# 32x32 triangular blocks inverted through powers of their 8x8 diagonal blocks, masks on GpSimd, and scaled values written by ScalarE

## The diff under test

The diagonal 8x8 blocks `B` of each 32x32 block of `NA` are cut out under a mask. Their inverse is (1+B)(1+B^2)(1+B^4), as B^8 is zero. The rest of the 32x32 block, `R`, is joined to it in the same manner, since it is nilpotent over four blocks. That makes six steps, S1 to S6, each with 24 products (6 heads, 4 quarters); in S2 and S5 one weight multiplies two blocks side by side (64 columns). The joins of quarters and halves stay. The masks (eight operations of 32 partitions per chunk) go to GpSimd, and so do the four copies of the diagonal blocks into `Um`. The identity blocks by ScalarE and the first level's product with the identity go away. `values` moves from two VectorE multiplications per chunk to six ScalarE copies with a scale. Semaphores of a step are kept per chunk position; orders of instructions on all engines are redrawn, the loads of `g_raw` wait for the state products of chunk 5 as well, and after the scan the two small powers on GpSimd come ahead of its two splits of gate weights.

```diff
 PE
-            def level_x(cc, lv):
-                    if lv < Q_LEVELS:
-                        for q in range(NQ):
-                            r = quarter(q)
-                            last = block(b, Q * q, Q * h, A[r, h, r],
-                                         T[r, h, :] if lv else ident_q[r, :])
-            def level_y(cc, lv):
-                            last = block(b, Q * q, YC + Q * h, U[r, h, :], X[r, h, :])
+            def step(cc, st):
+                A, T, U, S, B = NA[p], Tq[p], Uq[p], Xq[p], Bq[p]
+                if st == S4:
+                    pe.wait_ge(*masked(cc, 1))
+                pe.wait_ge(*ready(cc, st))
+                for h in range(HEADS):
+                    for q in range(NQ):
+                        r = quarter(q)
+                        w = {S2: U[r, h, :], S4: A[r, h, r]}.get(st, S[r, h, :])
+                        if st in (S2, S5):
+                            out, x = pair_of(cc)[r, :, h, :], B[r, :, h, :]
+                        else:
+                            out, x = ps[r, b, Q * h:Q * h + Q], (U if st == S6 else T)[r, h, :]
+                        last = t_.matmul(out, w, x, start=True, stop=True)
...
 VectorE
-            def new_blocks(cc, lv, src):
-                masked(T, lv, src).then_inc(s_t, 1)
-                v.transpose(flat(U), flat(T)).then_inc(s_u, 1)
-            def values(cc):
-                    v.tensor_tensor(heads(Vb[cc % RING], gr), grp3(5 + 2 * gr), bc(irk[:, cc, :], gr),
-                                    ALU.mult).then_inc(s_vb, 1)
+            def blocks_start(cc):
+                dve.wait_ge(*masked(cc, 0))
+                v.transpose(flat(T), flat(Xq[p])).then_inc(s_t[POS[cc]], 1)
+                v.tensor_tensor(Bq[p][:, 1], T[:, :, :], ident_q..., ALU.add)
+            def blocks_step(cc, step):
+                if step == S1:
+                    flip(U, B[:, 0]...).then_inc(s_t[POS[cc]], 1)
+                elif step == S2:
+                    v.tensor_tensor(T, B[:, 1], second, ALU.add)
+                    flip(S, b).then_inc(s_t[POS[cc]], 1)
+                elif step == S3:
+                    v.tensor_tensor(T, T, first, ALU.add).then_inc(s_t[POS[cc]], 1)
+                    flip(B[:, 1], flat(Tq[p]))
+                elif step == S4:
+                    flip(B[:, 0], flat(Xq[p])).then_inc(s_t[POS[cc]], 1)
+                elif step == S5:
+                    v.tensor_tensor(U, B[:, 1], second, ALU.add)
+                    flip(S, b).then_inc(s_t[POS[cc]], 1)
+                elif step == S6:
+                    ch.link(v.tensor_tensor(U, U, first, ALU.add))
+                    flip(T, flat(Uq[p])).then_inc(s_t[POS[cc]], 1)
...
 ScalarE
-                for q in range(2):
-                    a.activation(Th[p][quarter(q), :, quarter(q)], Tq[p][quarter(q), :, :],
-                                 ACT.Copy)
-                for q in range(NQ):
-                    last = a.activation(Um[cc % RING][quarter(q), :, quarter(q)],
-                                        Uq[p][quarter(q), :, :], ACT.Copy)
+            def half_diagonal(cc):
+                for q in range(2):
+                    last = a.activation(Th[POS[cc]][quarter(q), :, quarter(q)],
+                                        Tq[POS[cc]][quarter(q), :, :], ACT.Copy)
+            def values(cc):
+                for gr in range(2):
+                    act.wait_ge(s_vtr, 2 * cc + gr + 1)
+                    for n in range(G3):
+                        last = a.activation(Vb[cc % RING][:, h, :],
+                                            ps[:, 5 + 2 * gr, n * P:(n + 1) * P], ACT.Copy,
+                                            scale=irk[:, cc, h:h + 1])
...
 GpSimd
+            def masked_blocks(cc, dst, m, step):
+                for q in range(NQ):
+                    src = NA[POS[cc]][r, :, r]
+                    g.tensor_tensor(src if dst is None else dst[r, :, :], src,
+                                    m[r, :].unsqueeze(1).to_broadcast([Q, HEADS, Q]),
+                                    ALU.mult).then_inc(s_msk, 1)
+            def diagonal(cc):
+                for q in range(NQ):
+                    g.tensor_copy(Um[cc % RING][quarter(q), :, quarter(q)],
+                                  Uq[POS[cc]][quarter(q), :, :]).then_inc(s_um, 1)
...
+            blocks_of_8(0)
+            decay(1)
             decay_weights(2)
-            decay(1)
             w_lo_sub(NM + 1)
+            rk_tri(2)
+            blocks_of_8(1)
+            decay(2)
+            blocks_of_8(2)
+            for cc in BATCHES[0]:
+                blocks_between(cc)
...
 after the scan, GpSimd
+            for gr in range(2):
+                pool.wait_ge(s_oms, gr + 1)
+                g.tensor_tensor(oc[:, 1, r], oc[:, 0, r], mhalf[:, r], ALU.pow).then_inc(s_ort, 1)
+            pool.wait_ge(s_y6, 2)
             for h in range(G_POOL):
...
-                if h == 0:
-                    for gr in range(2):
-                        pool.wait_ge(s_oms, gr + 1)
-                        g.tensor_tensor(oc[:, 1, r], oc[:, 0, r], mhalf[:, r],
-                                        ALU.pow).then_inc(s_ort, 1)
-                    pool.wait_ge(s_y6, 2)
```

More of the change, by code:

```diff
@@ L42 @@
 NQ = P // Q
[L43 to L44 removed]
+B8 = 8
+QW = HEADS * Q
+S1, S2, S3, S4, S5, S6, X5, Y5, X6, Y6 = range(10)
+P2_COPY, M_COPY, X5_COPY, X6_COPY = range(4)
 YC = 2 * P
@@ L169, in build_program @@
     ones = small("ones", [P])
-    lmask = small("lmask", [Q_LEVELS, Q], BF16)
+    m8 = small("m8", [Q])
+    moff = small("moff", [Q])
     ident_q = small("ident_q", [Q])
@@ L491, in in_order, with product, copied, ready @@
             return steps * batch[0] + step * len(batch) + POS[cc] + 1
[L493 to L503, removed]
+        def product(cc, step):
+            return s_xmm[POS[cc]], (Y6 + 1) * BATCH[cc] + step + 1
+        def copied(cc, step):
+            return s_xc, in_order(cc, step, X6_COPY + 1)
+        def ready(cc, step):
+            return s_t[POS[cc]], (S6 + 2) * BATCH[cc] + step + 1
+        def masked(cc, step):
+            return s_msk, NQ * in_order(cc, step, 2)
         def drained(kind, cc, gr):
@@ L773, in _ @@
             decay_weights(4)
+            pool.wait_ge(s_slg, 5)
+            for cc in BATCHES[0]:
+                diagonal(cc)
             rk_tri(4)
@@ L777, in _ @@
             rk_tri(5)
+            pool.wait_ge(s_proj, NS)
+            g.memset(Sm[:, :, :], 0.0).then_inc(s_s, 2)
             decay(5)
-            pool.wait_ge(s_proj, NS)
+            pool.wait_ge(s_e, 2 * 6)
+            for cc in BATCHES[1]:
+                blocks_of_8(cc)
             for n in range(NB, RING):
                 g.memset(Um[n][:, :, :], 0.0).then_inc(s_zero, 1)
-            g.memset(Sm[:, :, :], 0.0).then_inc(s_s, 2)
+            pool.wait_ge(s_zero, RING)
+            for cc in BATCHES[1]:
+                blocks_between(cc)
             decay_weights(6)
+            rk_tri(6)
             pool.wait_ge(s_pms, 1)
             g.tensor_tensor(pstat[:, 2:3], pstat[:, 1:2], mhalf[:, 0:1], ALU.pow).then_inc(s_prt, 1)
[L787 to L791, removed]
+            decay(6)
+            decay_weights(7)
+            rk_tri(7)
+            for cc in BATCHES[1]:
+                diagonal(cc)
+            decay(7)
+            pool.wait_ge(s_e, 2 * NCH)
+            for cc in BATCHES[2]:
+                blocks_of_8(cc)
+            for cc in BATCHES[2]:
+                blocks_between(cc)
+            for cc in BATCHES[2]:
+                diagonal(cc)
             def d_lo_sub(j):
@@ L1445, in levels_t @@
-            def levels_t(batch, lv):
+            def blocks_start(cc):
+                p = POS[cc]
+                T = Tq[p]
+                dve.wait_ge(*masked(cc, 0))
+                if cc >= NB:
+                    dve.wait_ge(s_um, NQ * (before_in(cc) + 1))
+                    dve.wait_ge(s_th, before_in(cc) + 1)
+                v.transpose(flat(T), flat(Xq[p])).then_inc(s_t[POS[cc]], 1)
+                dve.wait_ge(*ready(cc, 0))
+                v.tensor_tensor(Bq[p][:, 1], T[:, :, :], ident_q[:, :].unsqueeze(1).to_broadcast(
+                    [P, HEADS, Q]), ALU.add)
@@ new lines, in quarters_joined, with halves_joined @@
+            def quarters_joined(cc):
+                U, p, b = Um[cc % RING], POS[cc], by_q(ps[:, bank(cc), YC:])
+                dve.wait_ge(*product(cc, Y5))
+                dve.wait_ge(s_zero, min(cc + 1, RING))
+                v.tensor_copy(Th[p][quarter(1), :, quarter(0)], b[quarter(1)])
+                for q in (0, 2):
+                    last = v.tensor_copy(U[quarter(q), :, quarter(q + 1)], b[quarter(q)])
+                last.then_inc(s_uh, 1)
+            def halves_joined(cc):
+                dve.wait_ge(*product(cc, Y6))
+                v.tensor_copy(Um[cc % RING][0:P // 2, :, P // 2:],
+                              by_q(ps[:, bank(cc), :], 2 * Q)[0:P // 2]).then_inc(s_uf, 1)
@@ L1446, in levels_t, with each @@
```

(123 more changed lines are left out.)

273 lines of the change are left out of this document (103 added, 170 removed).

## The computation

```python
lower = jnp.where(strict, jnp.einsum('bhnid,bhnjd->bhnij', kb, k) * decay, 0.0)
rhs = jnp.concatenate([v * beta[..., None], kb * jnp.exp(g)[..., None]], axis=-1)
sol = lax.linalg.triangular_solve(eye + lower, rhs, left_side=True, lower=True,
                                  unit_diagonal=True)
u, w = sol[..., :Dv], sol[..., Dv:]
def step(state, inp):
    v_new = u_c - jnp.einsum('bhik,bhkv->bhiv', w_c, state)
    o_c = ...
    state = (state * jnp.exp(g_last)[..., None]
             + jnp.einsum('bhik,bhiv->bhkv', k_c * jnp.exp(g_last - g_c)[..., None], v_new))
```

## Where the time went without the edit

| what | value |
|---|---|
| time, median of 3 | 609.19 us (608.45 to 617.26) |
| the profiled execution's own time | 602.57 us |
| its span on the slowest core | 601.0 us |
| TensorE products busy | 512.0 us (85%), 6321 |
| VectorE busy | 357.5 us (59%), 583 |
| GpSimd busy | 248.6 us (41%), 144 |
| ScalarE busy | 221.1 us (37%), 319 |
| granted TensorE clock, 300 to 320, 320 to 340, 340 to 360 us | 0.76, 0.50, 0.77 of full |
| DMA share, 300 to 440 us | 0.00 to 0.16 |

### One profiled run, no edit

How to read it: one execution, slowest core, us unless ns; L and a number is a source line. 1 busy time by engine, 2 the same in 40 slices (tenths; PEclk the granted TensorE clock), 3 DMA queues, 4 the chain that set the end, 5 groups by cost and what they waited for, 6 DMA issues and landing times.

```text
span 601.0 us, 15474 instructions; the slowest of 8 cores (591.4 to 601.0 us)
## 1 busy us (share of the span) xinstructions
PE 512.0 (85%) x6321; PEld 424.4 (71%) x6321; DVE 357.5 (59%) x583; ACT 221.1 (37%) x319; POOL 248.6 (41%) x144
## 2 busy tenths in 40 slices
PE   0989999999899996987697977888889679999983
PEld 0568678887677775886596876788777247787762
DVE  2588449568848787147356445556455359965643
ACT  4355241441420430531228012251144038566661
POOL 8864541330730667692522501300005700745572
PEclk9999979999799997867876679878999899999998
DMA  8989235245627762011000000000159847799930
GB/s 229 341 281 275 91 102 139 80 137 175 212 104 215 231 219 70 2 48 39 5 4 2 2 4 4 5 2 3 50 170 311 280 176 280 257 324 343 351 126 35
DMA packets 18377, 86.00 MB, mean 143 GB/s; under 512 B 2116, under 2 KB 2820, under 8 KB 13060
## 3 DMA queue, kind: packets, MB, share of 16 engines
q1 hardware_dynamic: 17312, 83.43, 42.0%
q10 hardware_dynamic: 772, 1.51, 0.8%
q0 software_dynamic: 224, 0.08, 0.1%
HBM read 84.49 MB, written 0.52 MB: 141 GB/s over the span
## 4 chain that ended last, share of the span: by engine, by line
PE 53%; issue 12%; POOL 10%; DMA 10%; DVE 9%; ACT 5%; SPq 0%; DVEq 0%; POOLq 0%; ACTq 0%
PE ps L1933 10%; PE ps L1857 10%; PE ps L1752 10%; DMA w_raw<-w_in 7%; PE ps L1798 4%; PE ps L2175 3%; PE ps L1718 2%; POOL d_lo L795 2%; POOL w_lo L699 2%; DMA g_raw<-w_gu 2%; PE ps L2135 2%; PE ps L1909 2%; DVE g_lo L1605 2%; PE ps L2202 2%; PE ps L2180 1%
## 5 line engine op out<-in xcount | busy, mean ns | idle before, releaser
L699 POOL TENSOR_TENSOR w_lo<-w_raw,w_hi 128x1024 fp32r<-128x1024 f32 x26 | 68.1, 2628 | 113.7 <-ACT w_hi L849 113.7
L795 POOL TENSOR_TENSOR d_lo<-d_raw,d_hi 128x2048 fp32r<-128x2048 f32 x11 | 56.0, 5100 | 112.9 <-ACT d_hi L969 112.9
L1605 DVE TENSOR_TENSOR g_lo<-g_raw,g_hi 128x2048 fp32r<-128x2048 f32 x20 | 55.5, 2804 | 21.1 <-ACT g_hi L964 21.1
L849 ACT ACTIVATE w_hi<-w_raw 128x1024 fp32r<-128x1024 f32 x26 | 27.4, 1057 | 97.4 <-DMA w_raw<-w_in 97.2
L1752 PE MATMUL ps<-hn_hi,w_lo 128*128 128x512 f32 x160 | 54.9, 425 | 1.9 <-POOL w_lo L699 1.9
L1752 PE MATMUL ps<-hn_lo,w_hi 128*128 128x512 f32 x160 | 51.7, 405 | 0.0
L1752 PE MATMUL ps<-hn_hi,w_hi 128*128 128x512 f32 x160 | 50.8, 399 | 0.0
L1257 DVE SCALAR_TENSOR_TENSOR ada_acc<-ada_w,cols,ada_acc 128x1024 f32<-128x1024 f32 x28 | 44.8, 1599 | 6.5 <-DMA ada_w<-w_ada 3.8
L1188 DVE SCALAR_TENSOR_TENSOR acc<-ps,cols,acc 128x1023 f32<-128x1023 f32 (+2 forms) x36 | 46.1, 1281 | 3.8
L964 ACT ACTIVATE g_hi<-g_raw 128x2048 fp32r<-128x2048 f32 x20 | 37.9, 1915 | 20.2 <-DMA g_raw<-w_gu 20.2
L732 POOL TENSOR_TENSOR Em<-Em,rkt 128x384 f32<-128x384 f32 x16 | 15.6, 998 | 71.0 <-ACT Em L898 71.0
(11 more groups left out here) (269 smaller groups left out, 1179.9 us busy)
## 6 DMA issues: line engine op xcount, KB each, us to landing
g_raw<-w_gu SPq DMA_DIRECT2D x22, 1024.0 KB, 11.3
ada_w<-w_ada SPq DMA_DIRECT2D x32, 512.0 KB, 5.0
w_raw<-w_in SPq DMA_DIRECT2D x26, 512.0 KB, 7.6
d_raw<-w_down SPq DMA_DIRECT2D x11, 1024.0 KB, 7.9
ada_mw<-w_adam SPq DMA_DIRECT2D x8, 1024.0 KB, 13.5
hn_f<-x_t SPq DMA_DIRECT2D x8, 512.0 KB, 10.4
wo<-w_out SPq DMA_DIRECT2D x1, 4096.0 KB, 16.0
gate_m<-b_ada ACTq DMA_DIRECT2D x1, 512.0 KB, 5.1
```

Source lines behind the costliest of these rows:

```text
L699: g.tensor_tensor(w_lo[slot(t)][:, :, :], w_raw[slot(t)][:, :, :], w_hi[slot(t)][:, :, :].bitcast(F32), ALU.subtract).then_inc(s_wlo, 1)
L795: g.tensor_tensor(d_lo[j % DS][:, :, :], d_raw[j % DS][:, :, :], d_hi[j % DS][:, :, :].bitcast(F32), ALU.subtract).then_inc(s_dlo, 1)
L849: a.activation(w_hi[slot(t)][:, :, :], w_raw[slot(t)][:, :, :], ACT.Copy).then_inc(s_whi, 1)
L1605: v.tensor_tensor(g_lo[h % GS][:, :, :], g_raw[h % GS][:, :, :], g_hi[h % GS][:, :, :].bitcast(F32), ALU.subtract).then_inc(s_glo, 1)
```

## On the chip

The edit saved 4.2% of the run time.

The changed kernel takes 582.74 us in the median (580.16 to 597.94), against 608.82 us for the kernel before. The ratio is 0.9581, with a 95% interval of 0.9502 to 0.9659: 4.2% faster, or some 26 us where about 15 were forecast. In some executions of every kernel here one die has a lower granted clock and the time is some per cent longer; a median or a range is of all executions, a ratio and its interval of the others alone. The profiled execution took 583.36 us, its slowest core (7) spans 581.8 us.

A forecast was written before the change was run, and what follows sets the result against it. The prediction took one interleaved chain of waits, mostly on TensorE, as the bound. Its terms summed to -19 us, taken as -15 us because some gaps overlap: 594 us, range 583 to 605.

The forecast's parts named there:

- 576 products fewer, 9.6 us, less 4 for wider ones: TensorE, levels inside 32x32: 576 fewer products at 17 ns save 9.6 us, 384 double-width ones return 4: about -6 us.
- Six dependent steps for nine, 3 us: Block inverse: six steps instead of nine dependent products shorten the wait per level: -3 us.
- Four of six diagonal copies to GpSimd, 5 us: Second and third batch: ScalarE's six diagonal copies per chunk hold the chain; four go to GpSimd: -5 us.
- Values off VectorE, 7 us in the first batch: Third chunk's values wait behind VectorE's pool windows; with ScalarE writing them, decay arguments and joins fit beside: -7 us.
- the products at half clock: Within the values term of -7 us: last products run in 7.5 us, clock 0.50 granted from 320 to 340 us.
- Powers ahead of the gate splits, 3 us: Tail: two small powers no longer stand behind a GpSimd weight subtraction that cost 3.0 us of the chain: -3 us.
- Masks on GpSimd, 5 us against it: GpSimd masks eight quarter blocks per chunk, 2.2 us before its first step, only partly behind other TensorE work: +5 us.
- the way to end not faster: GpSimd masks become the bound, also ahead of first-batch weight splits: some 12 us, about 606 us; within 2%: chance 0.35.

## Review

### Why the forecast direction was right, and most of its terms were not

The kernel was forecast at 594 us, 15 us faster, and came out 26 us faster, at 582.74 us. **The main cause is that TensorE has fewer instructions to get and to run.** The change takes 576 products away from the block inverses, and with them 2304 instructions, 9 of the 51 packets in which TensorE's instructions come. With that number of products given back, and nothing else changed, the kernel took 610.88 us: the whole gain was gone (28 us). With the same columns given back within the instructions that are left, it took 581.52 us: no loss was seen. So it is the number of instructions, and not the columns that go through the array. The traces say how the 28 us arise: in the inverses and the scan TensorE had 13 us more of busy time and 13 us more of waits inside its rows of small products, where no semaphore is waited for. Such waits are 0.56 to 1.16 us long in the stretch shown, and over eight cores 155 of 164 of them in the kernel before end 1.2 to 1.6 us behind the end of an instruction packet. That the supply of instructions makes these waits is read from the traces; no run changed the supply itself. Nor is it parted how much of the 28 us comes from the places of the returned products, which lie in three of the six dependent steps.

How the gain splits, in runs on the same chip: the moved work and the orders that do not hang on the new steps gave 10 us by themselves (607.01 to 597.07 us). All else that is new, at the old number of TensorE instructions, cost 14 us (to 610.88). The missing products give 28 us (to 583.03, the kernel with the values on VectorE, which times like the changed one). The prediction's points one by one:

- **576 products fewer, 9.6 us, less 4 for wider ones: mis-sized.** I divided 27.1 us of busy time by 1632 records and took a record for a product. A float32 product is two records, so the same row gives 33 ns, or 19 us. That is still not the 28 us measured, because busy time leaves out the wait for instructions: with the products given back it was 13 us of busy time (23 ns a product) and 13 us of waits. The 4 us for wider products were wrong as well: with 576 further products made twice as wide, no loss was seen.
- **Six dependent steps for nine, 3 us.** Not seen by itself. The kernel with the new, short row, the masks and the products given back took 14 us more than the one with the old nine steps and the moved work (610.88 and 597.07 us), so the shorter row brings less than the masks and the rest of the new steps cost.
- **Four of six diagonal copies to GpSimd, 5 us.** The copies left the chain in the second batch, and with the moved work alone that batch was 5 us shorter and the third 2. That run moved the values and some orders too, so it fits and is not shown for the copies alone. In the changed kernel VectorE's row of gains, state and right-hand sides (361 to 374 us) took the place of the copies.
- **Values off VectorE, 7 us in the first batch: wrong.** With the values multiplied by VectorE again the kernel took 583.03 us, and the first batch was no longer (75.1 us for 76.4). With the values on ScalarE and the old levels the first batch kept its 82 us. Nor did the products at half clock go, which were part of the price: on the slowest core the granted clock was 0.50 from 320 to 340 us before, and in the changed kernel it is 0.50 from 300 to 320 us, where the last products of the batch run. What shortened the first batch was the number of instructions (84.1 us with the products given back, 76.4 without).
- **Powers ahead of the gate splits, 3 us: seen, and given back.** The 3.15 us of "issue" that stood on the chain between two VectorE operations (core 5) are gone. But both splits of the gate weights now run behind the powers, and the second meets the residual addition on VectorE, which takes 3.4 us longer for it on every core, as the section after next shows. The stage kept its length, 31.4 and 31.3 us.
- **Masks on GpSimd, 5 us against it: too small.** With one operation for four in the first half of the masks alone, the kernel took 571.64 us, 10 us less than a kernel beside it with all masks. I priced an operation well (0.5 us expected, 0.59 measured). The sum had only the wait ahead of a chunk's first step; that they also stand ahead of the weight splits of the first batch was named as the way to end not faster, and left out of the sum. It came true in part: on six of eight cores the masks are 14 us of the chain there.
- **Not in the sum: the start of the inverses 4.5 us sooner.** Its likely source, the last wide weight split ahead of the decay weights, was put back alone: the inverses began 4 us later, and the end came at the same time (0.9555 and 0.9581 of the time before).

So large errors had opposite signs. The products brought 28 us where 6 were put down. The moved work and orders brought 10 where 15 were (copies, values, powers), and the new steps with their masks cost 14 where 2 were (masks less the shorter row). That the time fell within the range that was stated owes as much to this luck as to the sum.

### What to carry to other kernels

Count TensorE's instructions before its busy time where products are small: a float32 product with a 32x32 weight is four instructions. In the run that gave 576 of them back one cost 49 ns, and twice the columns cost nothing that was seen. So make small products wider, or fewer, and look for "issue" gaps inside a group and for the packets of the instruction queue around them. On GpSimd, cut the number of operations, not their partitions, and ask of each new operation what stands behind it in that engine's order.

### What the runs showed of the hardware that was not expected

- TensorE can wait for its own instructions: in rows of 32x32 products one packet of 16,384 bytes came in 3.3 to 3.8 us, with restart 1.3 to 1.4 us behind the packet's end, at a granted clock of 1.00. At that rate an instruction is 13 to 15 ns, and 5.4 ns in the burst behind a gap. Over eight cores 155 of 164 such waits of the kernel before ended 1.2 to 1.6 us behind a packet's end.
- A GpSimd multiplication of 192 columns took 0.59 us on 32 and on 128 partitions (594 and 591 ns), so four quarters by themselves were four times the price.
- A GpSimd operation held VectorE up. In the changed kernel, core 5, the addition of the residual took 4.05 us instead of the 0.69 us of the same line a little later, and it ended 0.5 us behind the end of GpSimd's split, which kept its usual 4.51 us. On all eight cores it took 4.04 to 4.06 us, and 0.69 us on all eight in the kernel before, where the split was over when the addition came. Timelines of VectorE and GpSimd (start us, us):

```profile
447.59 4.05 DVE L1652 TENSOR_TENSOR xo<-junk,xo 128x512 f32<-128x512 f32 x1
...
452.35 0.69 DVE L1652 TENSOR_TENSOR xo<-junk,xo 128x512 f32<-128x512 f32 x1
```

```profile
446.59 4.51 POOL L872 TENSOR_TENSOR g_lo<-g_raw,g_hi 128x2048 fp32r<-128x2048 f32 x1
```

The Trainium skill ("SBUF — State Buffer", section "SBUF: two separate sides") says that a VectorE operation with two SBUF inputs and a GpSimd operation that reads SBUF lock one port pair against each other for a whole instruction. The trace agrees: the addition has two SBUF inputs, and it took 3.4 us longer beside the split. The multiplication just ahead of it, which reads PSUM and one SBUF tensor, kept its 0.69 us while the split ran.
